# The selection mask goes into the position table, and the selected branch ahead of the local one, in the sample rows' attention

## The diff under test

The block choice is added to the position table `t_slc` in the key loop, behind the copy of key tile 12, in place of an add to the finished scores; the wait for the tables moves there with it. Behind the loop VectorE, ScalarE and TensorE each take the selected branch first and the local one second, and TensorE waits for the selected probabilities alone before their eight transposes.

```diff
--- before.py
+++ after.py
@@ -1369,11 +1369,12 @@
 
         pe.wait_ge(k_even, 12)
         pe.wait_ge(k_odd, 12)
+        pe.wait_ge(ps_ready, 2)
+        for c in range(8):
+            pe.transpose(pb(7)[:, 64 * c:64 * c + 64], s_slc[0:64, P * c:P * c + P], ident[0:64, 0:64])
         pe.wait_ge(ps_ready, 3)
         for c in range(4):
             pe.transpose(pb(6)[:, 64 * c:64 * c + 64], s_win[0:64, P * c:P * c + P], ident[0:64, 0:64])
-        for c in range(8):
-            pe.transpose(pb(7)[:, 64 * c:64 * c + 64], s_slc[0:64, P * c:P * c + P], ident[0:64, 0:64])
         for br in range(2):
             pe.transpose(pb(1)[0:NB, 300 + 64 * br:364 + 64 * br], p_new[0:64, br, :], ident[0:64, 0:64])
         pe.transpose(pb(1)[0:CMP_N, 432:496], s_cmp[0:64, :], ident[0:64, 0:64]).then_inc(p_turned, 1)
@@ -1425,10 +1426,10 @@
                 act.activation(s_cmp[0:64, :], s_cmp[0:64, :], ACT.Exp, bias=st_s[0:64, 0:1],
                                accum_out=st_s[0:64, 3:4]).then_inc(exp_s, 1)
         act.wait_ge(max_s, 2)
-        act.activation(s_win[0:64, :], s_win[0:64, :], ACT.Exp, bias=st_s[0:64, 1:2], accum_out=st_s[0:64, 4:5])\
+        act.activation(s_slc[0:64, :], s_slc[0:64, :], ACT.Exp, bias=st_s[0:64, 2:3], accum_out=st_s[0:64, 5:6])\
            .then_inc(exp_s, 1)
         act.wait_ge(max_s, 3)
-        act.activation(s_slc[0:64, :], s_slc[0:64, :], ACT.Exp, bias=st_s[0:64, 2:3], accum_out=st_s[0:64, 5:6])\
+        act.activation(s_win[0:64, :], s_win[0:64, :], ACT.Exp, bias=st_s[0:64, 1:2], accum_out=st_s[0:64, 4:5])\
            .then_inc(exp_s, 1)
         act.wait_ge(p_turned, 1)
         act.activation(pT_slc, pb(7).rearrange("p (c n) -> p c n", c=8), ACT.Copy).then_inc(pT_taken, 1)
@@ -1492,20 +1493,21 @@
                 cmp_probs()
             if n == 8:
                 select()
+            if n == 12:
+                dve.wait_ge(wv_tslc_ready, 64)
+                blocks = t_slc[0:64, 0:PAST].rearrange("p (j n) -> p j n", j=NBLK)
+                link(dve.tensor_tensor(blocks, blocks, sel_s[0:64, 0:NBLK, None].to_broadcast([64, NBLK, SEL]), ALU.add))
         dve.wait_ge(seq_scored, NB + 1)
         for br in range(2):
             link(dve.tensor_tensor(p_new[0:64, br, :], pb(1)[0:64, 256 + 8 * br:264 + 8 * br], rows_seq[0:64, :], ALU.mult))
         link(dve.tensor_reduce(s_slc[0:64, PAST:PAST + 1], p_new[0:64, 0, :], AX, ALU.add))
         link(dve.tensor_reduce(s_win[0:64, 512:513], p_new[0:64, 1, :], AX, ALU.add))
-        dve.wait_ge(wv_tslc_ready, 64)
+        link(dve.tensor_tensor(s_slc[0:64, 0:PAST], bank[1][0:64, :], t_slc[0:64, 0:PAST], ALU.add))
+        dve.tensor_reduce(st_s[0:64, 2:3], s_slc[0:64, :], AX, ALU.max, negate=True).then_inc(max_s, 1)
         link(dve.tensor_tensor(s_win[0:64, 0:512], pb(0)[0:64, :], t_win[0:64, 0:512], ALU.add))
         dve.tensor_reduce(st_s[0:64, 1:2], s_win[0:64, :], AX, ALU.max, negate=True).then_inc(max_s, 1)
-        link(dve.tensor_tensor(s_slc[0:64, 0:PAST], bank[1][0:64, :], t_slc[0:64, 0:PAST], ALU.add))
-        blocks = s_slc[0:64, 0:PAST].rearrange("p (j n) -> p j n", j=NBLK)
-        link(dve.tensor_tensor(blocks, blocks, sel_s[0:64, 0:NBLK, None].to_broadcast([64, NBLK, SEL]), ALU.add))
-        dve.tensor_reduce(st_s[0:64, 2:3], s_slc[0:64, :], AX, ALU.max, negate=True).then_inc(max_s, 1)
-        for br, s in ((1, s_win), (0, s_slc)):
-            dve.wait_ge(exp_s, 3 - br)
+        for br, s in ((0, s_slc), (1, s_win)):
+            dve.wait_ge(exp_s, 2 + br)
             w = st_s[0:64, 8 + br:9 + br]
             link(dve.reciprocal(w, st_s[0:64, 5 - br:6 - br]))
             link(dve.tensor_tensor(w, w, gates_s[0:64, 1 + br:2 + br], ALU.mult))
```

## What the kernel has to compute

```python
p_c = masked_softmax(s - slopes * dist, dist >= 0)             # compressed keys
imp = jnp.einsum('bgqn,nj->bgqj', jnp.sum(p_c, axis=2), overlap)
_, idx = lax.top_k(imp, n_sel)                                 # blocks to attend to
...
p_s = masked_softmax(s - slopes * dist, dist >= 0)             # selected blocks
p_w = masked_softmax(s - slopes * dist, mask)                  # local window
o = gate[..., 0, None] * o_c + gate[..., 1, None] * o_s + gate[..., 2, None] * o_w
```

## Baseline

| What | Before |
|---|---|
| Time, median of 3 (lowest to highest) | 1627.41 us (1627.23 to 1628.1) |
| Profiled execution: own time, span | 1627.16 us, 1625.2 us |
| PE (TensorE matmul), DVE (VectorE), ACT (ScalarE) busy | 93%, 59%, 40% of the span |
| Share of the chain that ended last | PE 77%, DVE 12%, issue 4%, ACT 3% |
| Last score product to first value product | 426.98 us to 438.65 us |
| Busy in 427.2 to 436.0 us | PE 0.14 us, DVE 7.75 us, ACT 2.06 us |
| DMA share in 427.2 to 436.0 us, and in 436.0 to 438.6 us | 0.90, 0.00 |
| VectorE idle before the key copy (L1464) at 413.09 us | 3.05 us |
| Key copies (L1464) before it | 408.47 us, 409.35 us |

### One profiled run, no edit

How to read it: one execution, slowest core, us unless ns; L and a number is a source line. 1 busy time by engine, 2 the same in 40 slices (tenths; PEclk the granted TensorE clock), 3 DMA queues, 4 the chain that set the end, 5 groups by cost and what they waited for, 6 DMA issues and landing times.

```text
span 1625.2 us, 27521 instructions
## 1 busy us (share of the span) xinstructions
PE 1511.3 (93%) x10221; PEld 1305.8 (80%) x10221; DVE 954.0 (59%) x1629; ACT 648.7 (40%) x1371; POOL 667.7 (41%) x658
## 2 busy tenths in 40 slices
PE   7999999998789899998997899999999999999994
PEld 6989999787467677765776799999999997677773
DVE  5583310333327899997336855555555558677767
ACT  6222312232116677677234544444444443222213
POOL 3472421542315444453126654554455543322214
PEclk9999999998889999999898999999999999999998
DMA  6131122535620000000301234444444448966632
GB/s 214 53 145 46 55 79 71 130 91 146 181 72 7 5 5 4 5 1 33 149 39 52 79 122 148 148 148 148 147 144 144 143 140 313 389 223 213 212 105 105
DMA packets 148637, 189.06 MB, mean 116 GB/s; under 512 B 16992, under 2 KB 112321, under 8 KB 148409
## 3 DMA queue, kind: packets, MB, share of 16 engines
q1 hardware_dynamic: 130138, 168.00, 31.6%
q0 software_dynamic: 4880, 11.91, 2.7%
q10 hardware_dynamic: 13488, 7.41, 1.7%
HBM read 135.41 MB, written 55.93 MB: 118 GB/s over the span
## 4 chain that ended last, share of the span: by engine, by line
PE 77%; DVE 12%; issue 4%; ACT 3%; DMA 2%; POOL 1%; SPq 0%; POOLq 0%; DVEq 0%; ACTq 0%
PE bankpair L2489 8%; PE bankpair L2490 8%; PE bankpair L2491 8%; PE bankpair L392 4%; PE bankpair L1045 4%; PE bankpair L393 4%; PE bankpair L396 4%; PE bankpair L2871 3%; PE bankpair L2873 3%; PE bankpair L2872 3%; PE bankpair L1878 3%; PE bankpair L1847 2%; PE bankpair L1963 2%; PE bankpair L1894 2%; PE bankpair L1964 2%
## 5 line engine op out<-in xcount | busy, mean ns | idle before, releaser
L2489 PE MATMUL bankpair<-b,a 128*128 128x256 f32 (+1 forms) x1232 | 349.7, 284 | 5.9 <-DVE wide L2583 5.6
L2490 PE MATMUL bankpair<-b,a 128*128 128x256 f32 (+1 forms) x1232 | 348.3, 283 | 0.0
L2491 PE MATMUL bankpair<-b,a 128*128 128x256 f32 (+1 forms) x1232 | 348.1, 283 | 0.0
L2550 POOL TENSOR_TENSOR a<-wide,a 128x512 fp32r<-128x512 f32 x121 | 172.9, 1438 | 162.9 <-ACT a L2544 129.1
L2489 PEld LDWEIGHTS bankpair<-b,a 128*128 128x128 f32 x1232 | 233.2, 189 | 6.5 <-DVE wide L2583 6.0
L2491 PEld LDWEIGHTS bankpair<-b,a 128*128 128x128 f32 x1232 | 233.8, 190 | 0.0
L2490 PEld LDWEIGHTS bankpair<-b,a 128*128 128x128 f32 x1232 | 233.5, 190 | 0.0
L392 PE MATMUL bankpair<-win_high,h_high 128*128 128x256 f32 (+2 forms) x648 | 188.0, 290 | 0.4 <-POOL win_low L564 0.4
L396 PE MATMUL bankpair<-win_low,h_high 128*128 128x256 f32 (+2 forms) x648 | 181.7, 282 | 0.0
L393 PE MATMUL bankpair<-win_high,h_low 128*128 128x256 f32 (+1 forms) x576 | 163.5, 284 | 0.0
L2144 POOL TENSOR_SCALAR work<-work,gate,small 128x640 f32<-128x640 f32 (+7 forms) x128 | 102.4, 804 | 121.6 <-DVE small L2298 121.2
(11 more groups left out here) (366 smaller groups left out, 3343.0 us busy)
## 6 DMA issues: line engine op xcount, KB each, us to landing
c<-act_scratch SPq DMA_DIRECT2D x70, 512.0 KB, 5.9
act_scratch<-act_high SPq DMA_DIRECT2D x77, 256.0 KB, 2.2
act_scratch<-wide SPq DMA_DIRECT2D x22, 640.0 KB, 4.6
w_raw<-in_w_gate SPq DMA_DIRECT2D x11, 1024.0 KB, 6.2
wide<-in_w_up SPq DMA_DIRECT2D x11, 1024.0 KB, 5.3
work<-in_w_in SPq DMA_DIRECT2D x7, 1024.0 KB, 6.3
w_raw<-in_w_down SPq DMA_DIRECT2D x6, 1024.0 KB, 5.8
act_scratch<-wide SPq DMA_DIRECT2D x22, 256.0 KB
```

The source lines that it names most:

```text
L2489: pe.matmul(out, wh, bh, start=first, stop=False, skip_group_check=True)
L2490: pe.matmul(out, wh, bl, start=False, stop=False, skip_group_check=True)
L2491: ins = pe.matmul(out, wl, bh, start=False, stop=(k == 3), skip_group_check=True)
L2550: pool.tensor_tensor(as_blocks(a_part[i][1][:, :]), w_source(u, i), as_blocks(a_part[i][0][:, :]).bitcast(F32), ALU.subtract)\
```

## Measured

About level: a run takes 0.19% more time than it did.

The median went from 1627.23 us to 1630.65 us (19 runs each); the ratio is 1.0019, with a 95% interval of 1.0012 to 1.0025. The change made the kernel slower by about 0.2%, although the part that it rewrites got shorter. The runs of the changed kernel spread over 1625.14 to 1632.59 us, those of the kernel before over 1625.22 to 1628.64 us.

A forecast was written before the change was run, and what follows sets the result against it. The prediction took one VectorE and ScalarE chain in the scoring tail as the bound, TensorE waiting; 1.23 + 1.25 + 0.85 + 0.2 - 1.11 = 2.4, with gaps about 2.5 us, so 1627.4 - 2.5 = 1624.9 us, range 1622.6 to 1626.6.

The forecast's parts named there:

- The local gain: Tail of the sample rows' scoring: value products start about 2.5 us earlier, net of 1.23 + 1.25 + 0.85 + 0.2 - 1.11 and small gaps.
- Mask add and exponential: Tail: mask add, 1.23 us, and selected branch's exponential, 1.25 us, leave the chain ahead of the value products.
- the eight selected transposes: Tail: run while VectorE weighs the local branch, saving 0.85 us, plus about 0.2 us of slow first start.
- the weighing of the local branch: Tail: formerly hidden behind the exponential, it now comes last in the chain and adds 1.11 us.
- The mask add, moved into the key loop: Key loop: uses VectorE's slack, delaying only a later-needed key copy; VectorE idles 3.05 us before the copy after that.
- Over 1 us lost if the clock's rise under the value products comes no earlier with them: Value products: if they start earlier but the clock does not rise earlier, over 1 us of the gain is lost.
- What follows is bound by the same chain of engines, so the gain should hold to the end: Everything from the value products on: the 2.5 us gain persists, 1627.4 - 2.5 = 1624.9 us.
- At half until 443 us and full after it: TensorE's clock around the value products: 11 matmuls issued in 2 us before 443 us, 18 after.
- The way to a slower time: Value products: clock low for three more sequences of 30 products, each 2.1 us dearer, giving 1631.2 us; slower by over 0.2%: 0.06.

## Looking back

### Why the prediction was wrong

The main cause: the tail became 2.5 us shorter as forecast, and the prompt attention behind it, whose instructions did not change, took 4.85 us longer (157.85 against 153.00 us up to its seventh query tile), because TensorE was granted half its clock in three stretches, 499.8 to 506.7, 510.0 to 513.5 and 564.5 to 568.0 us, that had run at full clock before. The time was lost where these stretches lie: 3.2 us between the third and the fifth query tile, around the first two, and 1.4 us between the fifth and the sixth, around the third.

- **The local gain, forecast 2.5 us: right in size, partly by terms that cancel.** Mask add and exponential, 1.23 and 1.25 us, left the chain, and the time from the last score product to the first value product fell from 11.67 to 9.21 us, by 2.46 us. The forecast also took the eight selected transposes out of the chain (0.85 + 0.2 us) and put the weighing of the local branch in (1.11 us). The chain shows the opposite: the transposes stayed in it, 1.08 us up to 433.43 us, and the weighing ended beside them, at 433.22 us. As the two terms nearly cancel, the sum came out.
- **The mask add, moved into the key loop and forecast to cost nothing there: right.** The profiled execution of the changed kernel was 1.08 us ahead at 398 us, before that add, and 1.07 us ahead behind the loop, at 427 us.
- **Over 1 us lost if the clock's rise under the value products comes no earlier with them: right in size.** From the first value product to the attention took 1.13 us longer, since the clock rose 6.6 us after that product and not 4.3 us. Net of that, tail and products gave 1.33 us.
- **"What follows is bound by the same chain of engines, so the gain should hold to the end": this is the step that failed.** The instructions of the attention are the same, but their speed is not fixed: the attention lost 4.85 us. With the 1.07 us that the execution was ahead by before, and 0.35 us won behind the attention's seventh query tile, it adds up: - 1.07 - 2.46 + 1.13 + 4.85 - 0.35 = 2.1 us, the difference of the two spans.
- **"At half until 443 us and full after it": true of the value products, but not of what follows.** In the trace of the kernel before, the clock was at half again inside the attention, from about 477 to 494 us (0.65 over 470 to 494 us). So that trace showed that the attention's clock can fall, though not that a shift of its start would add falls. The forecast gave the attention's clock no term.
- **The way to a slower time was right in kind, and wrong in place and price.** It let the clock stay low for three more sequences of value products, at 2.1 us each. The clock was low in the prompt attention instead. The price was also too small: the first sequence's 30 products, nearly all at half clock, took 6.76 us in the changed kernel and the second's, at full clock, 3.56 us, a difference of 3.2 us. The median of 1630.65 us lies 4 us above the range, and near the 1631.2 us of that way only by chance.

That the early start brings the low stretches, and not the new order: the old order with two VectorE steps left out, so that the tail was as short as the changed kernel's, took 1630.24 us against 1626.43 us for the kernel before beside it; the old order with only the mask add moved into the key loop took 1630.94 us. The changed kernel with ten useless transposes in front of the last sequence's value products took 1626.37 us, with the clock at 1.00 from 500 to 570 us; its attention began 0.4 us after that of the kernel before. The same ten transposes in the kernel before made 1633.78 us of 1626.52 us, so the added work does not by itself keep the clock up. A delay without TensorE work was not run: that the moment alone decides is not shown.

That the time goes with the clock is also seen within one program. Two runs of the changed kernel had a mean granted clock of 0.971 and took 1625.14 and 1625.34 us, the other seventeen had 0.967 to 0.970 and took 1628.78 to 1632.59 us. The Trainium skill states in "TensorE: Matmul & The Clock Gate", Part 1, that the throttled state is the default, that activity releases it, and that the number of matmuls before the release differs between runs of one kernel. The traces agree in that the value products began at 0.50 and went on at 1.00, and that the mean clock differs between runs of one program.

What stays open is how the chip comes to its decision. In the traces with no low stretch between 495 and 570 us the attention began 26.0 and 26.2 us after the clock's last rise (ten transposes in the changed kernel; the kernel before); in the traces with one or more it began 24.8 to 25.3 us after it (the changed kernel, the early mask alone, the shorter old tail) or 27.0 to 27.2 us after it (twenty transposes in the changed kernel, which took 1630.4 us; ten in the kernel before). That is an order among seven traces and no mechanism: TensorE's idle gaps in the attention are nearly the same in the kernels before and after. Filling two of these gaps with useless transposes in the changed kernel gave a median of 1628.29 us between two groups of runs and did not settle it.

### What to carry to other kernels

A saving of 2 or 3 us in front of a long stage of TensorE work is worth its own size only if the stage is granted the same clock; compare the clock of the stages behind the change, stretch by stretch, before judging the change itself. A cheap control is to give the saved time back as harmless TensorE work, or to cut as much from the old kernel in another way: if the time moves against the work, something other than the change's own steps decides it. Where several runs of one program differ by a few us, set their mean clocks beside them, and forecast small gains with a range that is wide on the slow side.

### What the runs showed of the hardware

Ten useless transposes ahead of the prompt attention, 1.2 us at the pace of the chain, moved the time by - 4.3 us in the changed kernel (- 3.6 us by the ratios to the kernel before) and by + 7.3 us in the kernel before. The first fall of the clock in the attention of the kernel after that the kernel before did not have came under an engine that was hardly idle: in 494.0 to 499.8 us of the kernel after TensorE was busy 5.20 of 5.80 us, with no gap longer than 0.50 us, and from 499.8 us it was at 0.51. The fall at 510.0 us came 1.2 us after the end of a gap of 1.11 us, and the one at 564.5 us in a gap of 1.54 us. The Trainium skill tells in "TensorE: Matmul & The Clock Gate", under "A second HAM failure mode: psum-queue depth-cycling", of a kernel in which frequent short idling between groups of matmuls made the clock go up and down. The three falls here, among gaps of at most 1.54 us, agree with that in kind; but the trace of the kernel before has nearly the same gaps (0.51, 1.08 and 1.54 us) without the falls, so the gaps alone do not explain them.
